# Row-wise norm sums, early weight loads and bias tables between passes at the head of a decoder step

## The chip, the cores and the metric

The kernel runs on one core of a Trainium2 chip. The metric is the time of one execution in device microseconds (us). The kernel before takes 2615.28 us, the median of three runs that lie between 2614.0 and 2616.84.

## The reference, cut to what matters

The program is one inference step of a two-layer decoder trunk (an even layer, then an odd one) for 256 prompt tokens and 64 sample tokens, 320 in all, with 2048 features. Only the head of the even layer is touched:

```python
def rms_norm(x, g):
    x32 = x.astype(jnp.float32)
    y = x32 * lax.rsqrt(jnp.mean(x32 * x32, axis=-1, keepdims=True) + EPS)
    return (y * g.astype(jnp.float32)).astype(x.dtype)

def even_layer(x, ...):
    z = rms_norm(x, norm_g) @ w_in              # (320, 2048) @ (2048, 13312)
    q, k, v, ga, glu, gb = split_cols(z, ...)
    ...                                         # dilated attention beside a convolution module
    return x + mix @ w_out, new_hists, new_conv
```

The attention adds a bias per head that depends on the bucketed distance: `rel_bias[t5_bucket(steps), heads]`. The kernel computes these biases once as small tables, each a product of the 32-row bias table (with one more row for the mask) and a constant one-hot matrix.

## The kernel before, in words

**Layout.** x comes in as rows (token on the partition) in `xrow`, 128 x 3 x 2048: two tiles of prompt tokens and one of 64 sample tokens. The projection needs it turned, as `xT`: 16 tiles of 128 features x 320 tokens. To keep single-precision accuracy every operand is split into a rounded part and a remainder: `xh` and `xl` (named xT_lo in the profile) for x, `w_hi` and `w_lo` for the weights.

**The projection** (`Proj`) runs over 26 groups of 512 output columns, each in four quarters of 512 input features. For a quarter TensorE does a first pass of 32 matmuls (`w_hi` with `xh` and `xl`, L322) and a second of 16 (`w_lo` with `xh`, L328), into four banks `zb`. ScalarE rounds the quarter's weights to `w_hi` (L361 or L365, into two buffers), VectorE subtracts (`w_lo`, L427). The sync engine's queue (SP) loads each quarter of 1 MB into one of four buffers, once TensorE has signalled that it is free (`freed`, and `tile_done` for the fourth): `sp.wait_ge(self.freed[q], ...)` ahead of the load at L295. These semaphores get their first counts in `Proj.pe`, thus where TensorE's program reaches the projection.

**Ahead of the projection**, in the order of TensorE's program: it waits for all of x (L540, L541), turns 16 tiles (L658; VectorE copies each, L725), sums the squares of `xT` over the partitions with a matmul by ones (L209), and makes 19 table jobs (L669), in two banks `rb` that ScalarE copies out and stores (L621, L623). Then ScalarE takes the root (L214), VectorE the reciprocal (L189) and for each tile the product with gain and root (L198); ScalarE rounds it (L218), VectorE subtracts (L195). ScalarE's first weight cast (L361) stands behind all 16 of its roundings, and TensorE's first matmul waits for it.

**GpSimd's queue** (POOL), strictly in order: the convolution's history and vectors (L557 to L560), the store of `xT` (L562), the 4 MB weight `pw` of the convolution's last product (L564, into the buffer `wide` that the one-hot matrix left), small copies (L566), the two large tables `toe_a` and `toe_c` that are spread out of the small ones from memory to memory (L582, L583), and then one copy of 0.96 MB of the attention cache for each pass of TensorE (L576).

**Names of the groups.** 0 to 3 are the inputs of the convolution (segment GLU), 4 and 5 its gate (GB, GB2), 6 and 7 the attention's gate (GA, GA2), 8 to 13 the queries (Q), 14 to 25 keys and values (K0 to K9). Ahead of group 4 TensorE turns the convolution's history (L679), ahead of group 8 new rows (L691); from group 8 on VectorE runs the convolution's taps beside the projection.

Of the kernel before, what the change touches and what calls it, by code (L numbers as in the profile page):

```python
# [16 lines left out]
P = 128  # L17
# [149 lines left out]
class Norm:  # L167

    def __init__(self, k, tag, xT, xn, gcol, ps, hi=None, lo=None):
        self.k, self.xT, self.xn, self.gcol, self.ps, self.hi, self.lo = k, xT, xn, gcol, ps, hi, lo
        self.sq = k.sb("sq" + tag, [P, 4, T])
        self.rs = k.sb("rs" + tag, [P, T])
        self.sq_ready, self.sq_used, self.root_done, self.chain, self.full, self.hi_made, self.ready = (
            k.sem(n + tag) for n in ("sq_ready", "sq_used", "root_done", "norm_chain", "xn_full", "xn_hi", "xn_ready"))

    def dve(self, dve, x_wait, free=None):

        k = self.k
        for t in range(KT):
            x_wait(dve, t)
            if t >= 4:
                dve.wait_ge(self.sq_used, t - 3)
            dve.tensor_tensor(self.sq[:, t % 4, :], self.xT[:, t, :], self.xT[:, t, :], ALU.mult).then_inc(self.sq_ready, 1)
        dve.wait_ge(self.root_done, 1)
        link = Chain(dve, self.chain)
        link(dve.reciprocal(self.rs[:, :], self.rs[:, :]))  # L189
        if free:  # L190
            free(dve)

        def lo(t):
            dve.wait_ge(self.hi_made, t + 1)
            dve.tensor_tensor(self.lo[:, t, :], self.xn[:, t, :], self.hi[:, t, :], ALU.subtract).then_inc(self.ready, 1)  # L195

        for t in range(KT):
            dve.scalar_tensor_tensor(self.xn[:, t, :], self.xT[:, t, :], self.gcol[:, t:t + 1], self.rs[:, :],  # L198
                                     ALU.mult, ALU.mult).then_inc(self.full if self.hi is not None else self.ready, 1)
            if self.hi is not None and t >= 2:  # L200
                lo(t - 2)
        if self.hi is not None:
            lo(KT - 2)
            lo(KT - 1)

    def pe(self, pe):
        for t in range(KT):
            pe.wait_ge(self.sq_ready, t + 1)
            pe.matmul(self.ps[:, 0:T], self.k.ones[:, :], self.sq[:, t % 4, :], start=(t == 0), stop=(t == KT - 1)  # L209
                      ).then_inc(self.sq_used, 1)  # L210

    def act(self, act):
        act.wait_ge(self.sq_used, KT)
        act.activation(self.rs[:, :], self.ps[:, 0:T], ACT.Sqrt, bias=self.k.eps[:, :], scale=1.0 / D).then_inc(self.root_done, 1)  # L214
        if self.hi is not None:
            for t in range(KT):
                act.wait_ge(self.full, t + 1)
                act.copy(self.hi[:, t, :], self.xn[:, t, :]).then_inc(self.hi_made, 1)  # L218


class Proj:
# [5 lines left out]
    def __init__(self, k, tag, w, rhs_hi, rhs_lo, banks, segs, zt=None, rows=None, row_banks=None, residual=None, after=None, scale=None):  # L227
# [17 lines left out]
        if rows is not None:  # L245
            self.rsb = k.sb("rows" + tag, [P, 3, GW])
            self.rows_done, self.rows_evac, self.rows_stored = (k.sem(n + tag) for n in ("rows_done", "rows_evac", "rows_stored"))
# [52 lines left out]
    def pe(self, pe, quarter_wait=None, before=None, inside=None, each=None):  # L300


# [4 lines left out]
        pe.sem_inc(self.hi_used, 2)  # L307
        for i, n, src, dst, rc, g0, r0 in self.segments():
# [3 lines left out]
            def group(it):  # L312
                for q in range(self.nq):
# [10 lines left out]
                    ins.then_inc(self.hi_used, 1)  # L324
                    pe.wait_ge(self.lo_ready, it * 4 + (4 * g0 + q + 3))
# [41 lines left out]
    def act(self, act, before=None, ahead=None, each=None):  # L367
# [36 lines left out]
        for seg in self.segments():  # L404
            i, n, last = seg[0], seg[1], seg[5] + seg[1] == self.n_groups
            if before and i in before:
                before[i](act)
            self.loop(act, seg, lambda it, first: group(it, seg, True, first), ahead, n - last, each)
            if last:
                group(n - 1, seg, False, (lambda q: each(n - 1, q)) if each else lambda q: None)  # L410
# [70 lines left out]
def block_even_in(nc, k):  # L481
# [5 lines left out]
    with k.scope():  # L487
# [16 lines left out]
        tab = y[0:CH, :, :].rearrange("p c t -> p (c t)")[:, 0:1024].rearrange("p (s n) -> p s n", s=2)  # L504
# [9 lines left out]
        x_loaded, g_loaded, tab_loaded, xt_stored = (k.sem(n) for n in ("x_loaded", "g1_loaded", "tab_loaded", "xt_stored"))  # L514
        consts_loaded, consts_set = k.sem("consts_loaded"), k.sem("consts_set")
        turned, xT_ready = k.sem("x_turned"), k.sem("xT_ready")
        tab_done, tab_evac = k.sem("tab_done"), k.sem("tab_evac")
        tab_stored = [k.sem(f"tab_stored{i}") for i in range(2)]
# [8 lines left out]
        norm = Norm(k, "1", xT, xT, gcol, nbank, hi=xh, lo=xl)  # L527

        GLU, GB, GB2, GA, GA2, Q, K0, K1, K2, K3, K4, K5, K6, K7, K8, K9 = range(16)
        proj = Proj(k, "1", k.w_in_even, xh, xl, banks,  # L530
                    [(4, Z_A, Z_A, None), (1, Z_GB, Z_GB, None), (1, Z_GB + GW, Z_GB + GW, None), (1, Z_GA, Z_GA, None),
# [3 lines left out]
                    zt=k.zt, rows=k.kv, row_banks=rbanks)  # L535
        with nc.Block() as block:
            @block.sync
            def _(sp):
                sp.dma_start(k.ident[:, :], k.c_ident).then_inc(consts_loaded, 16)
                sp.dma_start(xrow[:, 0:2, :], k.x_prompt.rearrange("(t p) n -> p t n", p=P)).then_inc(x_loaded, 16)  # L540
                sp.dma_start(xrow[0:NS, 2, :], k.x_sample).then_inc(x_loaded, 16)  # L541
                sp.dma_start(gcol[:, :], k.norm_even).then_inc(g_loaded, 16)
                sp.dma_start(onehot, k.c_onehot).then_inc(tab_loaded, 16)
                sp.dma_start(relb[0:NBUCK, :], k.rel_bias).then_inc(tab_loaded, 16)
                proj.sync(sp)
                sp.wait_ge(proj.z_stored, 16 * 27)
                sp.wait_ge(proj.rows_stored, 32 * 13)

            @block.gpsimd
            def _(pool):  # L550
                link = Chain(pool, consts_set)
                link(pool.memset(k.ones[:, :], 1.0))
                link(pool.memset(k.eps[:, :], EPS))
                link(pool.memset(relb[NBUCK:NBUCK + 1, :], 1.0))
# [25 lines left out]
                for i in range(2):  # L580
                    pool.wait_ge(tab_stored[i], 16 * len(jobs[i::2]))
                pool.dma_start(k.toe_a.rearrange("g h p n -> (g h) p n"), dram_ap(k.tab_a, P - 1, [(FW, NG * NH), (-1, P), (1, NP)])).then_inc(toe_stored, 16)  # L582
                pool.dma_start(k.toe_c, dram_ap(k.tab_c, P - 1, [(FW, CH), (-1, P), (1, NP)])).then_inc(toe_stored, 16)  # L583
# [4 lines left out]
                sent += send((4, 5, 6, 7))  # L588
                pool.wait_ge(c_evac, 4)
# [25 lines left out]
            def _(act):  # L615

                for n, (parts, m, width, dst) in enumerate(jobs):
                    act.wait_ge(tab_done, n + 1)
                    if n >= 2:
                        act.wait_ge(tab_stored[n % 2], 16 * (n // 2))  # L620
                    act.copy(tab[0:m, n % 2, 0:width], rbanks[n % 2][0:m, 0:width]).then_inc(tab_evac, 1)  # L621
                    act.wait_ge(tab_evac, n + 1)
                    act.dma_start(dst, tab[0:m, n % 2, 0:width]).then_inc(tab_stored[n % 2], 16)  # L623
                norm.act(act)
# [21 lines left out]
                proj.act(act, {GB2: glu_exp, K3: deviation, K4: silu_exps, K7: lambda e: gate_exps(e, 0), K8: lambda e: gate_exps(e, 1)})  # L646
                for i in range(2):
                    act.wait_ge(tab_stored[i], 16 * len(jobs[i::2]))

            @block.tensor  # L650
            def _(pe):
                pe.wait_ge(consts_loaded, 16)
                pe.wait_ge(x_loaded, 32)
                for t in range(KT):
                    if t >= 4:
                        pe.wait_ge(xT_ready, t - 3)
                    for j, m in enumerate((P, P, NS)):
                        ins = pe.transpose(banks[t % 4][:, j * P:j * P + m], xrow[0:m, j, t * P:(t + 1) * P], k.ident[0:m, 0:m])  # L658
                    ins.then_inc(turned, 1)
                pe.wait_ge(consts_set, 3)  # L660
                norm.pe(pe)
                pe.wait_ge(tab_loaded, 32)

                def tables(pe):
                    for n, (parts, m, width, dst) in enumerate(jobs):
                        if n >= 2:
                            pe.wait_ge(tab_evac, n - 1)
# [2010 lines left out]
```

## Time and profile before

| | |
|---|---|
| median of three runs | 2615.28 us |
| span of the profiled execution, first to last instruction | 2613.9 us |
| TensorE busy | 2340.0 us, 90% of the span |
| weight loads into TensorE | 2091.2 us, 80% |
| VectorE, ScalarE, GpSimd busy | 47%, 30%, 13% |
| mean granted TensorE clock | 0.941 of full speed |
| moved by DMA | 686.11 MB, mean 262 GB/s |

No time is given for the profiled execution beyond its span, so the 1.4 us between 2613.9 and 2615.28 are what lies around the span, or the spread of the runs. The page's row of 40 slices (65.3 us each) shows TensorE at 7 tenths in the first slice and at 9 or more in slices 2 to 9: the head of the program is the one place in the first half where this engine has less to do. In the rows below, "PEclk" is the clock that TensorE was granted, as a share of 2.4 GHz, and "DMA" the busy share of the core's 16 DMA engines. A row of a stretch reads: start:end, its length, then busy us (x instructions) of TensorE's matmuls (PE), its weight loads (PEld), VectorE (DVE), ScalarE (ACT) and GpSimd (POOL), the granted clock, the DMA share, GB/s.

### The profile page before, as it was taken

The numbers are of one execution on the slowest core, as the hardware profiler recorded it, in microseconds if no ns is written. First come the engines' busy times: TensorE is split into PE (matmuls) and PEld (weight loads), VectorE is DVE, ScalarE is ACT, GpSimd is POOL, SyncE is SP. The second block draws the span as 40 slices with busy tenths as digits, with TensorE's granted clock in tenths as the row PEclk, the third lists the DMA queues.
The fourth block names the chain that finished last, engine by engine and source line by source line (L and its number), as shares of the span: only waits on it lengthen the run. The fifth ranks groups of instructions, "written<-read, shape, count | busy, mean of one in ns | idle before, by whom it ended". The sixth has DMA issues, their size and how long they took to land. (4 is left out here: it accounts for less than half of the span.)

```text
span 2613.9 us, 49665 instructions
## 1 busy us (share of the span) xinstructions
PE 2340.0 (90%) x18794; PEld 2091.2 (80%) x18794; DVE 1241.1 (47%) x2259; ACT 771.1 (30%) x1144; POOL 340.8 (13%) x560
## 2 busy tenths in 40 slices
PE   7699999988999958999599999976999999877597
PEld 3699999988889936767499999974888888666497
DVE  2435599943536514434255337720334434427443
ACT  1433333333323312222133223311333333214233
POOL 0100100000000012222035011003000000003022
PEclk8899999999999979999899999997999999859799
DMA  4999989977759879999787999976654554323496
GB/s 118 326 316 325 310 292 311 315 249 248 269 227 332 307 266 350 396 393 397 272 326 272 341 337 369 324 259 161 208 197 161 174 180 143 128 85 114 152 341 209
DMA packets 246793, 686.11 MB, mean 262 GB/s; under 512 B 33701, under 2 KB 67021, under 8 KB 243259
## 3 DMA queue, kind: packets, MB, share of 16 engines
q1 hardware_dynamic: 194380, 397.65, 44.2%
q0 software_dynamic: 25680, 250.05, 26.7%
q10 hardware_dynamic: 26624, 36.91, 4.0%
q8 instruction: 75, 1.23, 0.2%
q14 instruction: 34, 0.28, 0.0%
HBM read 631.32 MB, written 250.80 MB: 337 GB/s over the span
## 5 line engine op out<-in xcount | busy, mean ns | idle before, releaser
L427 DVE TENSOR_TENSOR w_lo<-w,w_hi 128x2048 fp32r<-128x2048 f32 x180 | 419.1, 2337 | 266.0 <-ACT w_hi L365 252.2
L365 ACT CAST w_hi<-w 128x2048 fp32r<-128x2048 f32 x176 | 335.1, 1907 | 678.0 <-PE zb L322 258.3
L322 PE MATMUL zb<-xh,w_hi 128*128 128x320 f32 x1664 | 493.4, 310 | 23.9 <-ACT w_hi L361 20.6
L322 PE MATMUL zb<-xT_lo,w_hi 128*128 128x320 f32 x1664 | 491.2, 309 | 0.0
L322 PEld LDWEIGHTS zb<-xh,w_hi 128*128 128x128 f32 x1664 | 313.8, 189 | 25.2 <-ACT w_hi L361 20.7
L322 PEld LDWEIGHTS zb<-xT_lo,w_hi 128*128 128x128 f32 x1664 | 313.9, 189 | 0.2
L328 PE MATMUL zb<-xh,w_lo 128*128 128x320 f32 x1664 | 266.1, 312 | 15.5 <-DVE w_lo L427 15.5
L328 PEld LDWEIGHTS zb<-xh,w_lo 128*128 128x128 f32 x1664 | 252.5, 191 | 16.5 <-DVE w_lo L427 16.5
L1989 PE MATMUL hb<-xtc,cmp_w 128*128 128x254 f32 x1024 | 252.0, 383 | 0.7 <-ACT xtc L1920 0.7
L322 PE MATMUL zc<-xh,w_hi 128*128 128x320 f32 x704 | 208.4, 311 | 1.5 <-DVE xT L434 1.4
L322 PE MATMUL zc<-xl,w_hi 128*128 128x320 f32 x704 | 207.7, 310 | 0.0
L1989 PEld LDWEIGHTS hb<-xtc,cmp_w 128*128 128x128 f32 x1024 | 182.3, 191 | 22.1 <-issue 3.8
L1032 PE MATMUL kps<-ident,ka 128*128 128x128 f32 x832 | 138.2, 292 | 17.0 <-DMA ka<-in_cache_a_kv 17.0
L1920 ACT COPY xtc<-xrb 128x512 f32<-128x512 f32 x128 | 74.9, 585 | 250.3 <-PE xrb L1979 250.3
L576 POOL DMA_DIRECT2D out<-in_cache_a_kv x100 | 49.9, 499 | 720.2 <-PE zb L322 720.2
L1003 DVE COPY ktt<-kps 128x512 f32<-128x512 f32 x104 | 71.9, 692 | 147.3 <-PE kps L1032 147.3
L1032 PEld LDWEIGHTS kps<-ident,ka 128*128 128x128 f32 x832 | 91.6, 145 | 57.7 <-issue 39.7
L322 PEld LDWEIGHTS zc<-xh,w_hi 128*128 128x128 f32 x704 | 132.7, 189 | 2.1 <-issue 1.9
L322 PEld LDWEIGHTS zc<-xl,w_hi 128*128 128x128 f32 x704 | 132.6, 188 | 0.1
L328 PE MATMUL zc<-xh,w_lo 128*128 128x320 f32 x704 | 112.5, 313 | 3.3 <-DVE w_lo L427 3.3
L1003 ACT COPY ktt<-kps 128x512 f32<-128x512 f32 x104 | 60.9, 586 | 178.7 <-PE kps L1032 178.7
L328 PEld LDWEIGHTS zc<-xh,w_lo 128*128 128x128 f32 x704 | 106.9, 191 | 3.6 <-DVE w_lo L427 3.6
(413 smaller groups left out, 3480.5 us busy)
## 6 DMA issues: line engine op xcount, KB each, us to landing
out<-in_cache_a_kv POOLq DMA_DIRECT2D x144, 960.0 KB, 6.8
w<-in_w_in_even SPq DMA_DIRECT2D x104, 1024.0 KB, 7.9
ka<-in_cache_a_kv SPq DMA_DIRECT2D x24, 2048.0 KB, 19.3
va<-in_cache_a_kv SPq DMA_DIRECT2D x24, 2048.0 KB, 22.8
w<-in_w_in_odd SPq DMA_DIRECT2D x44, 1024.0 KB, 8.0
sel<-in_cache_c_kv SPq DMA_DIRECT2D x128, 256.0 KB, 5.1
out<-in_cache_a_kv POOLq DMA_DIRECT2D x32, 1008.0 KB, 6.7
raw<-in_cache_c_kv SPq DMA_DIRECT2D x120, 256.0 KB, 4.0
```

The lines of the kernel that those rows point to most:

```text
L322: ins = pe.matmul(self.banks[c][:, 0:T], self.hi[:, q % 2, j, c * P:(c + 1) * P], x[:, q * self.kq + j, :], start=(q == 0 and j == 0 and m ...
L328: ins = pe.matmul(self.banks[c][:, 0:T], self.lo[:, q, j, c * P:(c + 1) * P], self.xh[:, q * self.kq + j, :], start=False, stop=(q == self ...
L365: act.copy(self.hi[:, q % 2, :, :], self.wt[:, q % 4, :, :]).then_inc(self.hi_ready, 1)
L427: dve.tensor_tensor(self.lo[:, q, :, :], self.wt[:, q, :, :], self.hi[:, q % 2, :, :], ALU.subtract).then_inc(self.lo_ready, 1)
L576: pool.dma_start(*pieces[sent + n]).then_inc(copied, 16)
L1003: copy(ktt[:, q % 2, :], kps[q % 2][:, :]).then_inc(sem, 1)
L1032: ins = pe.transpose(kps[q % 2][:, j * P:(j + 1) * P], kt[g][:, r, h * HD:(h + 1) * HD], k.ident[:, :])
L1920: act.copy(xt[:, 2 * kv:2 * kv + 2, :, chunks:chunks + 2 * n].rearrange("p g l (u n) -> p u (g l) n", n=n), xr[:, :].rearrange("p (u c n) ...
L1989: ins = pe.matmul(hb[i][:, 0:CG * NCS], cmp.w1[:, i, l, :], xt[:, 2 * i:2 * i + 2, l % CS, l // CS:l // CS + NCS], start=(l == 0), stop=(l ...
```

## The change

x comes in four pieces of 512 columns, each with its own semaphore. A new class `RowNorm` stands in for `Norm`: the squares are summed along the rows as the pieces land, on ScalarE for the prompt tokens (with an accumulating output) and on VectorE for the sample tokens; the root is taken on a 128 x 3 column; three diagonal matrices and a matmul by ones spread it over the partitions. TensorE turns tiles 0 to 7 ahead of the first group and tiles 8 to 15 between the passes of its first two quarters. ScalarE copies the tiles out, into buffers that are otherwise idle then (`y`, `z`, `rows`), from which POOL stores x in three parts. The first counts of the weights' semaphores stand first in TensorE's program (`pe_open`). The 19 table jobs stand, three to a place, between the two passes of the first two quarters of groups 4 to 7. The first segment is cut into one group and a loop of three.

```diff
+    def squares_act(self, act, x_in, consts_set):
+        for c in range(4):
+            act.wait_ge(x_in[c], 32)
...
+            for j in range(2):
+                act.activation(self.junk[:, (2 * c + j) * GW:(2 * c + j + 1) * GW], self.xrow[:, j, c * GW:(c + 1) * GW], ACT.Square,
+                               accum_out=self.ss[:, j, c:c + 1]).then_inc(self.ss_act, 1)
+        act.wait_ge(self.total, 1)
+        act.activation(self.col[:, 0, :], self.col[:, 1, :], ACT.Sqrt, bias=self.k.eps[:, :], scale=1.0 / D).then_inc(self.rooted, 1)
...
+    def turn(self, pe, t):
+        if t >= 8:
+            pe.wait_ge(self.kept, t - 3)
+        for j, m in enumerate((P, P, NS)):
+            ins = pe.transpose(self.home[t][:, j * P:j * P + m], self.xrow[0:m, j, t * P:(t + 1) * P], self.k.ident[0:m, 0:m])
+        ins.then_inc(self.turned, 1)
...
+    def keep(self, act, t):
+        act.wait_ge(self.turned, t + 1)
+        act.copy(self.raw(t), self.home[t][:, 0:T]).then_inc(self.kept, 1)
...
+    def pe_open(self, pe):
         for q in range(self.nq - 1):
             pe.sem_inc(self.freed[q], 1)
         pe.sem_inc(self.tile_done, 4)
         pe.sem_inc(self.hi_used, 2)
...
                     ins.then_inc(self.hi_used, 1)
+                    if mid and i in mid and n == 1:
+                        mid[i](q)
                     pe.wait_ge(self.lo_ready, it * 4 + (4 * g0 + q + 3))
...
-                sp.dma_start(xrow[:, 0:2, :], k.x_prompt.rearrange("(t p) n -> p t n", p=P)).then_inc(x_loaded, 16)
-                sp.dma_start(xrow[0:NS, 2, :], k.x_sample).then_inc(x_loaded, 16)
+                for c in range(4):
+                    s = slice(c * GW, (c + 1) * GW)
+                    sp.dma_start(xrow[:, 0:2, s], k.x_prompt[:, s].rearrange("(t p) n -> p t n", p=P)).then_inc(x_in[c], 16)
+                    sp.dma_start(xrow[0:NS, 2, s], k.x_sample[:, s]).then_inc(x_in[c], 16)
...
-                pool.wait_ge(xT_ready, KT)
-                pool.dma_start(k.xt.rearrange("(k p) t -> p k t", p=P), xT[:, :, :]).then_inc(xt_stored, 16)
-                pool.wait_ge(tab_done, len(jobs))
-                pool.dma_start(pw[:, :, :], k.conv_pw_w.rearrange("(c p) n -> p c n", p=P)).then_inc(pw_in, 16)
+                for lo, hi, buf in ((0, 8, y[:, :, :]), (8, 12, proj.z[:, :, :]), (12, 16, rawx)):
+                    pool.wait_ge(norm.kept, hi)
+                    pool.dma_start(k.xt[lo * P:hi * P, :].rearrange("(k p) t -> p k t", p=P), buf).then_inc(xt_stored, 16)
+                pool.dma_start(onehot, k.c_onehot).then_inc(tab_loaded, 16)
...
+                def x_tiles(q):
+                    for t in range(4 * q, 4 * q + 4):
+                        if q:
+                            norm.keep(act, t)
+                        norm.make_hi(act, t)
+                    if q == 3:
+                        act.wait_ge(xt_stored, 48)
...
+                proj.pe_open(pe)
                 pe.wait_ge(consts_loaded, 16)
...
+                def tables(slot, q):
+                    if q >= 2:
+                        return
+                    slot += q
...
+                    for n, (parts, m, width, dst) in list(enumerate(jobs))[3 * slot:3 * slot + 3]:
+                        if n >= 3:
+                            pe.wait_ge(tab_evac, n - 2)
                         for heads, c, o, w in parts:
-                            ins = pe.matmul(rbanks[n % 2][0:m, o:o + w], relb[:, heads], onehot[:, c:c + w], start=True, stop=True)
+                            ins = pe.matmul(rbanks[n % 3][0:m, o:o + w], relb[:, heads], onehot[:, c:c + w], start=True, stop=True)
```

The sync engine's queue at the start of the program, before. `xrow` is x, `gcol` the norm's gain, `wide` the one-hot matrix, `w` the first quarter of the projection's weights; the ISA row is the wait for its buffer.

```order
L539 DMA ident<-in_c_ident 128x128
L540 DMA xrow<-in_x_prompt 128x2x2048
L541 DMA xrow<-in_x_sample 64x2048
L542 DMA gcol<-in_norm_even 128x16
L543 DMA wide<-in_c_onehot 33x7390
L544 DMA relb<-in_rel_bias 32x24
L272 UNCONDITIONAL_BRANCH
L272 ISA
L295 ISA
L295 DMA w<-in_w_in_even 128x4x512
```

The same queue at the same place, now (L583 to L588 are the loads of x and the gain, L323 the weights).

```order
L583 DMA ident<-in_c_ident 128x128
L586 DMA xrow<-in_x_prompt 128x2x512
L587 DMA xrow<-in_x_sample 64x512
L586 DMA xrow<-in_x_prompt 128x2x512
L587 DMA xrow<-in_x_sample 64x512
L586 DMA xrow<-in_x_prompt 128x2x512
L587 DMA xrow<-in_x_sample 64x512
L586 DMA xrow<-in_x_prompt 128x2x512
L587 DMA xrow<-in_x_sample 64x512
L588 DMA gcol<-in_norm_even 128x16
L300 UNCONDITIONAL_BRANCH
L323 DMA w<-in_w_in_even 128x4x512 x4
```

The one-hot matrix and the bias table have left this queue for POOL's, and the four weight loads of the first group stand right behind x.

TensorE's program between the last turned tile and the tables, before: all 16 tiles, then the sum of squares, then the tables, and only then the projection.

```order
L658 MATMUL zb<-ident,xrow 128x128 x2
L658 MATMUL zb<-ident,xrow 128x64
L209 MATMUL nb<-sq,ones 128x320 x16
L669 MATMUL rb<-wide,relb 8x384 x3
L669 MATMUL rb<-wide,relb 16x384
L669 MATMUL rb<-wide,relb 8x128 x3
L669 MATMUL rb<-wide,relb 8x8 x3
```

The same engine now, in the first quarter of the first group: the end of the first pass (L355), four tiles turned into the banks `rb` and `nb` (L220), and the second pass (L363).

```order
L355 MATMUL zb<-xh,w_hi 128x320
L355 MATMUL zb<-xT_lo,w_hi 128x320
L220 MATMUL rb<-ident,xrow 128x128 x2
L220 MATMUL rb<-ident,xrow 128x64
L220 MATMUL rb<-ident,xrow 128x128 x2
L220 MATMUL rb<-ident,xrow 128x64
L220 MATMUL rb<-ident,xrow 128x128 x2
L220 MATMUL rb<-ident,xrow 128x64
L220 MATMUL nb<-ident,xrow 128x128 x2
L220 MATMUL nb<-ident,xrow 128x64
L363 MATMUL zb<-xh,w_lo 128x320 x16
```

Eight of the 16 tiles moved from ahead of the projection into its first two quarters.

TensorE now, in the second quarter of group 4, from the end of the first pass to the start of the second, with buffer numbers: one place for tables.

```order
L355 MATMUL zb3<-xh1,w_hi1 128x320
L355 MATMUL zb3<-xT1_lo,w_hi1 128x320
L746 MATMUL rb0<-wide,relb 16x384
L746 MATMUL rb1<-wide,relb 8x128 x3
L746 MATMUL rb1<-wide,relb 8x8 x3
L746 MATMUL rb2<-wide,relb 8x128 x3
L746 MATMUL rb2<-wide,relb 8x8 x3
L363 MATMUL zb0<-xh1,w1_lo 128x320 x4
```

Before, no table stood in a group; now there are seven such places, in groups 4 to 7, the last with one job.

## Rows read from the trace of the kernel before

**Rows 1.** Stretches of the start: length, PE, PEld, DVE, ACT, POOL, clock, DMA, GB/s.

```profile
0.00:16.00 16.00, 0.00 (x0) 0.00 (x0) 0.00 (x0) 1.28 (x1) 4.80 (x15) 1.00 0.91 254
16.00:46.00 30.00, 28.37 (x88) 15.21 (x88) 15.38 (x32) 1.15 (x3) 1.20 (x1) 1.00 0.36 113
46.00:66.00 20.00, 19.32 (x109) 8.77 (x109) 0.00 (x0) 7.08 (x15) 0.00 (x0) 0.52 0.06 14
66.00:88.00 22.00, 1.37 (x5) 0.55 (x4) 16.38 (x34) 12.01 (x22) 7.50 (x11) 0.50 0.98 373
88.00:200.00 112.00, 112.00 (x755) 112.00 (x756) 36.28 (x16) 35.24 (x28) 5.39 (x11) 0.99 0.91 308
```

**Rows 2.** Timeline of the start: start us, us, engine line, operation [idle before, releaser].

```profile
16.25 14.71 PE L658 MATMUL zb<-ident,xrow 128*128 128x128 f32 x48 [16.25 <-DMA xrow<-in_x_sample]
...
65.98 59.22 SPq L295 DMA_DIRECT2D w<-in_w_in_even  x9
...
72.66 1.48 DVE L198 SCALAR_TENSOR_TENSOR xT<-xT,gcol,rs 128x320 f32<-128x320 f32 x3
...
76.64 0.49 DVE L195 TENSOR_TENSOR xT_lo<-xT,xh 128x320 fp32r<-128x320 f32 x1
...
85.77 1.89 ACT L361 CAST w_hi<-w 128x2048 fp32r<-128x2048 f32 x1
...
87.72 0.63 PE L322 MATMUL zb<-xh,w_hi 128*128 128x320 f32 x1 [20.63 <-ACT w_hi L361]
...
93.83 2.39 PEld L328 LDWEIGHTS zb<-xh,w_lo 128*128 128x128 f32 x16
```

**Rows 3.** Groups by line and shape: count, busy us, mean ns of one.

```profile
L2391 ACT ACTIVATION_READ_ACCUMULATOR scp<-scp,stpc 128x1 f32 x96 | 17.9, 187 | 0.0
L1956 ACT ACTIVATE s_sc<-s_sc,st_sc 128x512 f32<-128x512 f32 x24 | 17.0, 711 | 13.3 <-DVEq L2236 13.3
...
L2497 DVE TENSOR_SCALAR scp<-scp,stpc 128x128 f32<-128x128 f32 x32 | 7.6, 280 | 0.0
...
L214 ACT ACT_TABLE_LOAD x1 | 1.3, 1283 | 0.4 <-ACT y L621 0.4
```

**Rows 4.** DMA issues of the start: engine, count, KB each, median us to landing.

```profile
xrow<-in_x_prompt SPq DMA_DIRECT2D x1, 2048.0 KB, 11.2
xrow<-in_x_sample SPq DMA_DIRECT2D x1, 512.0 KB, 14.2
...
w<-in_w_in_even SPq DMA_DIRECT2D x4, 1024.0 KB, 13.8
...
toe_a<-tab_a POOLq DMA_DIRECT2D x1, 3072.0 KB, 31.6
toe_c<-tab_c POOLq DMA_DIRECT2D x1, 2048.0 KB, 40.1
```

**Rows 5.** Chain of waits: one first pass at full clock.

```profile
2485.01 4.69 PE zd L322 x32
```

**Rows 6.** ScalarE's timeline while tables are made, one row for each job.

```profile
47.76 0.49 ACT L621 COPY y<-rb 8x408 f32<-8x408 f32 x1 [0.45 <-PE rb L669]
...
57.69 0.49 ACT L621 COPY y<-rb 8x408 f32<-8x408 f32 x1 [0.94 <-PE rb L669]
59.41 0.57 ACT L621 COPY y<-rb 16x512 f32<-16x512 f32 x1 [1.23 <-PE rb L669]
61.11 0.57 ACT L621 COPY y<-rb 16x512 f32<-16x512 f32 x1 [1.13 <-PE rb L669]
```

**Rows 7.** Stretches around the turned history (204) and the new rows (331).

```profile
204.00:206.00 2.00, 1.81 (x14) 1.44 (x13) 1.61 (x5) 1.33 (x1) 0.00 (x0) 1.00 0.87 163
...
331.00:333.00 2.00, 2.00 (x9) 2.00 (x9) 2.00 (x9) 0.03 (x1) 0.00 (x0) 0.50 0.76 279
```

**Rows 8.** Weight loads of the whole run by their line, from issue to landing.

```profile
DMA to landing us min/median/max: 4.7/8.0/23.9
```

**Rows 9.** The stretch after the projection's last group.

```profile
925.00:935.00 10.00, 0.00 (x0) 0.00 (x0) 0.00 (x0) 0.07 (x1) 0.00 (x0) 0.61 0.33 121
```

More of the change, by code:

```diff
@@ L164, in stage_pieces @@
     return k.cache_pieces[lo:lo + PIECES[stage]]
[L167 to L174, printed above, removed]
-        self.rs = k.sb("rs" + tag, [P, T])
[L176 to L187, printed above, removed]
-        link = Chain(dve, self.chain)
[L189 to L218, printed above, removed]
@@ L307, in pe @@
         pe.sem_inc(self.hi_used, 2)
+    def pe(self, pe, quarter_wait=None, before=None, inside=None, each=None, mid=None, opened=False):
+        if not opened:
+            self.pe_open(pe)
         for i, n, src, dst, rc, g0, r0 in self.segments():
@@ L365, in make_hi, with act @@
         act.copy(self.hi[:, q % 2, :, :], self.wt[:, q % 4, :, :]).then_inc(self.hi_ready, 1)
-    def act(self, act, before=None, ahead=None, each=None):
+    def act(self, act, before=None, ahead=None, each=None, beside=None):
         if self.residual is None:
@@ L407, in act @@
                 before[i](act)
+            if beside and i in beside and n == 1:
+                group(0, seg, True, beside[i])
+                continue
             self.loop(act, seg, lambda it, first: group(it, seg, True, first), ahead, n - last, each)
@@ L578, in send @@
                     return n
[L580 to L583, printed above, removed]
                 sent += send((1, 2, 3))
@@ L588, in _ @@
                 sent += send((4, 5, 6, 7))
+                pool.wait_ge(tab_done, len(jobs))
+                pool.dma_start(pw[:, :, :], k.conv_pw_w.rearrange("(c p) n -> p c n", p=P)).then_inc(pw_in, 16)
+                for i in range(3):
+                    pool.wait_ge(tab_stored[i], 16 * len(jobs[i::3]))
+                pool.dma_start(k.toe_a.rearrange("g h p n -> (g h) p n"), dram_ap(k.tab_a, P - 1, [(FW, NG * NH), (-1, P), (1, NP)])).then_inc(toe_stored, 16)
+                pool.dma_start(k.toe_c, dram_ap(k.tab_c, P - 1, [(FW, CH), (-1, P), (1, NP)])).then_inc(toe_stored, 16)
                 pool.wait_ge(c_evac, 4)
@@ L650, in _ @@
+                for i in range(3):
+                    act.wait_ge(tab_stored[i], 16 * len(jobs[i::3]))
             @block.tensor
             def _(pe):
+                proj.pe_open(pe)
                 pe.wait_ge(consts_loaded, 16)
[L653 to L659, printed above, removed]
@@ L660, in _ @@
-                pe.wait_ge(consts_set, 3)
[L661 to L667, printed above, removed]
+                for t in range(7):
+                    if t % 4 == 0:
+                        pe.wait_ge(x_in[t // 4], 32)
+                    norm.turn(pe, t)
+                pe.wait_ge(consts_set, 3)
```

133 lines of the change are left out of this document (101 added, 32 removed).

## The prediction

> **What bounds the kernel now.** I read the page's slices first: TensorE is the busiest engine, and the first slice is its emptiest in the projection. Then the stretches of the start [rows 1]: from 88 to 200 us TensorE is busy in all 112.0 us at a clock of 0.99, so from there on it sets the pace; until 16 us it does nothing, and from 66 to 88 us it is busy for 1.37 of 22 us. The reader should also see the DMA column: 0.06 from 46 to 66 us, while nothing that the projection needs is being loaded. Third, the timeline [rows 2]: x is in at 16.25, the first weight load is issued at 65.98 only (its semaphore is given once TensorE has passed the tables), and the first matmul of the projection runs at 87.72, released by a weight cast that stands behind all 16 roundings of x. So the end of the program is set here by the date of the first projection matmul, and from then on by the instructions in TensorE's stream.
>
> **The opening, part by part.** What goes: the 16 turns and sums ahead of the norm, the tables, and the norm over all of x, all between 16.25 and 87.72. What stands there now is a chain from the last piece of x, which I put at the date of before, 16.25 [rows 2]. Two squares of 128x512 with an accumulator: the nearest row, an exponential of that shape, is 0.71 plus 0.19 for reading the accumulator, so 2 x 0.90 = 1.8 [rows 3]; the six earlier ones lie beside the loading. The root's table, 1.28 [rows 3], and the root on three columns, about 0.2 (the accumulator read is the nearest small one). VectorE's reciprocal and three diagonals, 4 x 0.28 = 1.1 [rows 3]. Three small matmuls and a copy, which no row shows: one turned tile, 14.71 / 16 = 0.92, plus a copy of 0.49, so 1.4 [rows 2]. Sum: 16.25 + 1.8 + 1.3 + 0.2 + 1.1 + 1.4 = 22.05. Then the first four tiles, which took from 72.66 to 76.64 + 0.49, 4.5 us [rows 2], hence 26.5. ScalarE must also cast the first weights (1.89 [rows 2]) ahead of the first rounding; that lies mostly beside the spreading of the root, and I add 0.5. First matmul: 27.0 in place of 87.72, **-60.7 us**.
>
> The bounds of this term. The prompt's part alone landed 11.2 after its issue, the sample's 14.2 [rows 4], issued half a microsecond later; if x lands 3.5 us sooner, the start is 23.5. If the four weight loads of 1 MB share the DMA engines with x instead of following it, 4.2 MB at the 373 GB/s of a full stretch [rows 1] are 11.2 us, and the start is 38.2. I stay near the first, since the weights are issued behind x on the same queue. The onehot matrix leaves this stretch, which helps; pieces of 2 KB rows beside the history's load on POOL's queue may hurt.
>
> **The first group.** It takes in eight turned tiles: 8 x 0.92 = **+7.4 us** [rows 2]. The other engines keep up by my count: for each quarter ScalarE has four copies and four roundings in turn with VectorE's products, about 1.55 a tile, so 6.2, plus the cast of 1.89, 8.1 in all; TensorE needs 4.69 for a first pass [rows 5], 3.7 for four tiles and 2.4 for a second pass [rows 2], 10.8 in the two quarters that turn tiles, and tiles of quarters 2 and 3 are ready 4 us ahead. ScalarE's new wait for the store of x stands ahead of its cast for group 1 and of the copies out of `zb`; the last tile is copied some 13 us before TensorE ends the group, and 0.65 MB at 373 GB/s take 1.8 plus latency. Cost nothing; without this cover the excess over 13 us is paid in full.
>
> **The tables in groups 4 to 7.** At half clock a job of 408 columns takes (57.69 - 47.76) / 7 = 1.42 and one of 512 takes 1.70 [rows 6]; the four of 384, by columns, 1.28. 8 x 1.42 + 5 x 1.70 + 4 x 1.28 + two small ones = 25.2 at the 0.50 of that stretch, **+12.6 us** at full clock. TensorE has no idle time there to hide them (112.0 of 112.0 in groups 0 to 3 [rows 1]), so nothing is taken off; the upper bound is 25.2, the lower about 11 if the wait for `w_lo` behind them goes. Their new waits are for copies by ScalarE that are some 5 us old by then.
>
> **The clock.** TensorE's granted clock fell to 0.52 in the stretch of the tables though it was busy for 19.32 of 20 us [rows 1], and it stood at 0.50 at 331 us after the new rows and a short wait; but it stayed at 1.00 through the turned history at 204 [rows 7]. A fall is dear: the first pass at 87.72 took 93.83 - 87.72 = 6.1 in place of 4.69 [rows 2, 5], so 1.4. There are nine new places of 2 to 4 us (two of turned tiles, seven of tables): 0 to 9 x 1.4 = 12.6. I take **+2.0**, nearer to the history row, which is the likest.
>
> Here a rule speaks against the change. The row first: TensorE turned tiles for 14.71 of the 30 us from 16 to 46, and the clock stood at 1.00 [rows 1, 2]. The Trainium skill, "TensorE: Matmul & The Clock Gate", section "Part 4: PE-mode transpose", holds that turning does not count as activity for the clock. By the rule the two places with turned tiles would lose 2 x 1.4 = 2.8, and the sum would be 0.8 higher than with my 2.0; by the row they lose nothing.
>
> **DMAs moved.** `pw`, `toe_a` and `toe_c`, 9 MB that were under way while the first groups' weights came, now come behind POOL's copies of group 7, thus into groups 8 to 10. A weight buffer is given back after its second pass and wanted three quarters later, 3 x 7.1 less the cast of 1.9, so a load has 19.4 us; the median is 8.0 [rows 8], and 13.8 while the same 9 MB were under way before [rows 4], with TensorE busy all the time from 88 us [rows 1]. Cost nothing, with up to 10 us if the slowest landing, 23.9 [rows 8], held for two groups: 2 x 4.5.
>
> **Sum.** -60.7 + 7.4 + 12.6 + 2.0 = -38.7. The profiled span of 2613.9 becomes 2575.2, and with the 1.4 us by which the median exceeds the span, 2576.6.
>
> **Rivals.** First, the clock falls at most of the nine places and stays down into the pass behind: 12.6 instead of 2.0, so 2587. For it speaks the stretch of tables [rows 1], against it the history [rows 7]. The Trainium skill, in the same page's "HAM oscillation" section, describes such a fall at every burst; no row here shows it at places this short.
>
> Second, weights late. Either the first quarter's weights and x share the engines (start 38.2, 11 us more, 2588) or the 9 MB slow two groups (2586). For it: a DMA share of 0.91 through groups 0 to 3 [rows 1]. Against it: x is first in its queue, and the same burst cost nothing before.
>
> Third, no change: the stage is held by its DMAs, and what TensorE gains comes back as a wait for copies at its end; 2615. For it again 0.91. Against it: after the last group the DMA engines are at 0.33 [rows 9], so the copies have no backlog.
>
> Fourth, slower: the burst in groups 8 to 11 holds the weight loads for longer than they have. Each microsecond above 19.4 is paid once a group; over four groups the gain is eaten from a landing of 19.4 + 38.7 / 4 = 29.1 on, and at 31 the kernel takes 2576.6 + 4 x 11.6 = 2623. For it: `toe_c` needed 40.1 to land and the copies of groups 8 to 11 now queue behind it [rows 4]. Against it: that is POOL's queue, and loads on SP's landed in 13.8 beside it.
>
> **How the numbers follow.** Forecast 0.65, its own range 2567 to 2583 (start 23.5 to 30, clock 0 to 5); clock rival 0.12; late weights 0.12; no change 0.05; slower 0.06. The range of 8 in 10 reaches from 2566 to 2593 and takes in the first two rivals. A measurement of this kernel can tell about 0.2%, 5 us, from no change: the first three cases are faster by more, 0.89.
>
> **What would show it.** Right: the first weight load issued before 10 us, the first L355 matmul between 24 and 30, group 1 some 37 us later, and 11 to 14 us of L746 in groups 4 to 7 with a clock of 1.00 around them. Wrong: idle time of TensorE in group 0 ahead of L355 put down to VectorE's remainder or a weight load; casts of groups 8 to 11 that wait for weights while TensorE stands; a stage end that is not 39 us earlier.

## The result, and the profile after

The changed kernel takes 2598.69 us (median of four runs, 2593.92 to 2599.85) beside 2616.06 for the kernel before on the same chip: a ratio of 0.9925, 95% interval 0.991 to 0.994. It is faster by 17 us where 39 were forecast, and lies outside the predicted range of 2566 to 2593. The profiled spans are 2598.1 and 2613.9, so the two traces differ by 15.8 us.

**The stretches of the head**, to be read beside [rows 1]; columns as there. The cuts fall on the first projection matmul (31.35) and on the ends of groups 0, 3, 7, 8 and 9, where an end is the date at which ScalarE issues the group's store (`zt<-z`).

```profile
16.00:31.35 15.35, 5.31 (x18) 3.26 (x19) 9.43 (x21) 11.13 (x24) 0.00 (x0) 1.00 0.92 311
31.35:66.38 35.03, 35.03 (x221) 33.13 (x222) 22.54 (x29) 17.90 (x32) 7.38 (x13) 1.00 0.60 202
66.38:151.01 84.63, 84.40 (x577) 84.16 (x575) 25.61 (x13) 28.02 (x24) 5.83 (x12) 1.00 0.93 316
151.01:282.24 131.23, 130.78 (x905) 121.51 (x906) 63.46 (x51) 47.79 (x53) 11.79 (x20) 1.00 0.85 291
282.24:315.95 33.71, 30.68 (x210) 29.89 (x208) 33.58 (x83) 9.34 (x8) 8.32 (x15) 1.00 0.97 358
315.95:368.21 52.26, 35.38 (x195) 34.45 (x194) 30.59 (x75) 8.90 (x8) 1.95 (x4) 0.80 0.80 294
```

TensorE is busy from 31.35 to 282 with next to nothing lost (0.7 of 250.9 us), tables and turned tiles included, at a clock of 1.00. Then, in the last row, group 9 takes 52.26 us: this one group gives back 24.1 us of the gain, since it took 28.15 before. TensorE works 35.38 of the 52.26 and waits for 16.9; the other 7.2 us of the loss are longer work, at a clock that stands at 0.80 over the group in place of 1.00 before.

**The start**, to be read beside [rows 2].

```profile
8.78 50.60 SPq L323 DMA_DIRECT2D w<-in_w_in_even  x7
...
21.08 0.63 ACT L191 ACTIVATE xT<-xrow 128x512 f32<-128x512 f32 x1 [0.99 <-DMA xrow<-in_x_sample]
...
22.44 1.28 ACT L194 ACT_TABLE_LOAD   x1
23.73 0.30 ACT L194 ACTIVATE rscol<-rscol,eps 128x3 f32<-128x3 f32 x1
...
25.10 1.51 PE L227 MATMUL nb<-rsdiag,ones 128*128 128x128 f32 x6 [5.70 <-DVE rsdiag L211]
...
31.35 0.60 PE L355 MATMUL zb<-xh,w_hi 128*128 128x320 f32 x1 [3.17 <-issue]
```

The first weight load is issued at 8.78 instead of 65.98. The last piece of x is in at 21.08 (16.25 before), and from there to the first matmul it is 10.27 us; 10.75 were forecast.

**What holds group 9**: the waits from 282 to 368 us (us in total, times, longest), then the time from issue to landing of all weight loads (beside [rows 8]).

```profile
ACT w_hi L400 <- DMA w<-in_w_in_even: 50.3, 5, 16.3
DVE w_lo L465 <- ACT w_hi L400: 21.7, 4, 11.1
...
PE zb L355 <- ACT w_hi L400: 16.6, 3, 9.4
```

```profile
DMA to landing us min/median/max: 4.9/8.0/42.2
```

ScalarE's cast waits for weights, VectorE for the cast, TensorE for both. The slowest landing is 42.2 us and lies in this stretch. The 23.9 of [rows 8] lies elsewhere, among the first four loads, issued from 65.98 on; from 280 to 420 us the slowest landing before was 12.8. GpSimd's queue shows what else is under way:

```profile
280.17 0.91 POOL L632 DMA_DIRECT2D wide<-in_conv_pw_w  x1
281.13 1.66 POOL L635 DMA_DIRECT2D toe_a<-tab_a  x1
282.79 1.06 POOL L636 DMA_DIRECT2D toe_c<-tab_c  x1
...
289.90 0.52 POOL L622 DMA_DIRECT2D out<-in_cache_a_kv  x1
299.18 0.51 POOL L622 DMA_DIRECT2D out<-in_cache_a_kv  x1 [8.76 <-PE zb L355]
306.22 0.49 POOL L622 DMA_DIRECT2D out<-in_cache_a_kv  x1 [6.53 <-PE zb L355]
```

In the kernel before, the same queue at the burst's old place, and what it moved from 66 to 88 us (packets, MB, share of the 16 engines):

```profile
73.99 1.64 POOL L582 DMA_DIRECT2D toe_a<-tab_a  x1 [1.80 <-DMA tab_hw<-y]
75.62 1.06 POOL L583 DMA_DIRECT2D toe_c<-tab_c  x1
122.59 0.51 POOL L576 DMA_DIRECT2D out<-in_cache_a_kv  x1 [45.91 <-PE zb L322]
```

```profile
q0 software_dynamic: 1069, 4.31, 49.6%
```

There `toe_c` landed 40.1 us after its issue [rows 4], at 115.7, and the first copy of the cache went out at 122.59: no cache copy stood behind the burst (the 9.4 MB of `pw`, `toe_a` and `toe_c`). Now the first copy follows 7 us behind it and one more comes with every pass. So the two places are not alike, and the forecast had taken the one for the other.

**The moved stretches.** The line of all table matmuls (instructions, shortest/median/longest ns, first and last start) and the four tiles turned inside the first quarter:

```profile
L746 PE MATMUL rb<-wide,relb x118: 166/267/599, 158.3 to 257.9; 33*8 33x128 f32 x48, 33*8 33x8 f32 x48, 33*16 33x512 f32 x10, 33*8 33x384 f32 x6
```

```profile
37.57 1.73 PE L220 MATMUL rb<-ident,xrow 128*128 128x128 f32 x9
39.23 0.64 PE L220 MATMUL nb<-ident,xrow 128*128 128x128 f32 x3
39.80 2.62 PE L363 MATMUL zb<-xh,w_lo 128*128 128x320 f32 x16
```

Four tiles take 39.80 - 37.57 = 2.2 us. The tables are read from the group lengths, before and after: 32.73 and 36.09 (group 4), 28.02 and 33.54, 28.16 and 33.10, 28.16 and 28.50 (group 7), together 14.2 us.

### The profile page after: what moved, and what is told of

It reads as the page before. It is cut to its first block and busy times, and to the rows that moved or that the text cites. A ratio compares the mean times of both kernels' runs of the same rounds, so it can differ in the third digit from the quotient of the medians.

```text
span 2598.1 us, 49581 instructions
## 1 busy us (share of the span) xinstructions
PE 2325.7 (90%) x18768; PEld 2085.6 (80%) x18768; DVE 1232.8 (47%) x2240; ACT 780.2 (30%) x1176; POOL 337.8 (13%) x565
## 3 DMA queue, kind: packets, MB, share of 16 engines
q0 software_dynamic: 25808, 251.03, 27.1%
## 5 line engine op out<-in xcount | busy, mean ns | idle before, releaser
L355 PE MATMUL zb<-xh,w_hi 128*128 128x320 f32 x1664 | 498.1, 313 | 24.3 <-ACT w_hi L400 20.1
L355 PE MATMUL zb<-xT_lo,w_hi 128*128 128x320 f32 x1664 | 495.3, 311 | 0.0
L355 PEld LDWEIGHTS zb<-xh,w_hi 128*128 128x128 f32 x1664 | 317.9, 191 | 26.7 <-issue 24.9
L355 PEld LDWEIGHTS zb<-xT_lo,w_hi 128*128 128x128 f32 x1664 | 316.7, 190 | 0.2
L363 PE MATMUL zb<-xh,w_lo 128*128 128x320 f32 x1664 | 265.6, 311 | 15.1 <-DVE w_lo L465 15.1
L363 PEld LDWEIGHTS zb<-xh,w_lo 128*128 128x128 f32 x1664 | 251.0, 190 | 18.8 <-DVE w_lo L465 16.2
L355 PE MATMUL zc<-xh,w_hi 128*128 128x320 f32 x704 | 208.0, 310 | 3.5 <-ACT w_hi L400 2.1
L355 PE MATMUL zc<-xl,w_hi 128*128 128x320 f32 x704 | 207.2, 309 | 0.0
L355 PEld LDWEIGHTS zc<-xh,w_hi 128*128 128x128 f32 x704 | 132.3, 188 | 4.4 <-issue 4.2
L355 PEld LDWEIGHTS zc<-xl,w_hi 128*128 128x128 f32 x704 | 132.3, 188 | 0.1
L363 PE MATMUL zc<-xh,w_lo 128*128 128x320 f32 x704 | 112.0, 312 | 3.3 <-DVE w_lo L465 3.3
L363 PEld LDWEIGHTS zc<-xh,w_lo 128*128 128x128 f32 x704 | 106.4, 190 | 3.6 <-DVE w_lo L465 3.6
## 6 DMA issues: line engine op xcount, KB each, us to landing
ka<-in_cache_a_kv SPq DMA_DIRECT2D x24, 2048.0 KB, 16.7
```

Source lines behind the costliest of these rows:

```text
L355: ins = pe.matmul(self.banks[c][:, 0:T], self.hi[:, q % 2, j, c * P:(c + 1) * P], x[:, q * self.kq + j, :], start=(q == 0 and j == 0 and m ...
L363: ins = pe.matmul(self.banks[c][:, 0:T], self.lo[:, q, j, c * P:(c + 1) * P], self.xh[:, q * self.kq + j, :], start=False, stop=(q == self ...
```

## The experiments

For all kernels the same account, in us against the kernel before, each from one profiled run. "Group 9" is its length; the next column is how much earlier the last group of the projection ends (922.75 before). Three more parts of the span follow: from there to the first score matmul of the attention (17.22 before), the attention to the first matmul of its output projection (359.87), and all the rest (1314.06). The four differences add up to that of the span. e1 and e5 were timed four times, the other experiments once.

| kernel | first matmul | group 9 | projection ends | wait behind it | attention | rest | span |
|---|---|---|---|---|---|---|---|
| changed | 31.35 | 52.26 | -14.6 | -0.9 | +4.8 | -5.2 | -15.8 |
| e1, spreads late | 29.16 | 28.15 | -38.4 | -1.1 | +3.9 | -3.5 | -39.1 |
| e2, no copies in groups 8 to 11 | 28.85 | 28.70 | -39.7 | -2.5 | +5.6 | +1.9 | -34.6 |
| e3, 4 KB packets | 30.33 | 28.16 | -28.4 | +20.5 | +7.1 | +0.6 | -0.2 |
| e4, x first | 24.86 | 55.09 | -17.9 | -1.1 | +10.5 | -3.3 | -11.8 |
| e5, e1 and e4 | 25.36 | 28.15 | -39.2 | -1.2 | +6.5 | -2.4 | -36.3 |
| e6, e1 with weights opened late | 35.95 | 28.15 | -30.9 | +1.8 | +8.8 | -3.5 | -23.8 |
| e7, before with the burst moved | 88.34 | 44.82 | +15.9 | -0.9 | +4.1 | -0.9 | +18.2 |
| e8, 15 KB packets | 28.38 | 34.75 | -35.9 | +1.0 | +6.6 | -5.2 | -33.5 |
| e9, `pw` late | 30.42 | 32.68 | -28.7 | -1.2 | +5.9 | -4.3 | -28.3 |

**e1: the two spreads behind group 19.**

```diff
-                pool.dma_start(k.toe_a...)   # and toe_c, with their waits, ahead of send(range(8, 20))
+                pool.dma_start(k.toe_a...)   # the same, behind send(range(8, 20))
```

> Edit: the two table spreads toe_a and toe_c (5 MB) go from behind group 7 to behind the copies of group 19; pw (4 MB) stays. In the changed kernel group 9 takes 52.3 us between its two stores of z instead of 28.2, with weight loads landing up to 42.2 us after their issue; from there on it is 15 us ahead of the kernel before instead of 37.6. Theory A (the 9 MB burst itself takes the DMA engines' turns from the weights) and theory B (the cache copies that pile up behind the burst do, since each of their packets is 61 KB and holds an engine for about 2.4 us, against 0.085 us for a 2 KB packet of weights) both expect group 9 at 28 to 31 us and a time of 2574 to 2580, as long as group 20 (67 us, DMA half idle) hides the 5 MB. A third theory, that the loss comes from the later start of the convolution's taps on VectorE and not from DMA, expects group 9 still above 45 us and 2598.

Measured: 2578.36 us (2576.51 to 2585.32), ratio 0.9865, interval 0.9839 to 0.989. Group 9 is back at 28.15, and from 280 to 420 us the slowest landing is 14.9. The mended kernel stands 1.8 us above the forecast time. What was lost in group 9 was lost to the burst with the spreads in it; `pw` alone, with copies behind it, costs nothing there. The third theory is out, since group 9 recovers with the taps left where they were.

**e2: the burst stays, the 16 cache copies of groups 8 to 11 are left out** (that part of the cache isn't written).

```diff
-                sent += send(range(8, 20))
+                sent += 16
+                sent += send(range(12, 20))
...
-                pool.wait_ge(copied, 16 * sent)
+                pool.wait_ge(copied, 16 * (sent - 16))
```

> Leaves the 16 cache copies of groups 8 to 11 out altogether (16 of 176 copies of the cache are missing in the output); pw, toe_a and toe_c stay where the change put them. Theory A (the burst itself starves the weights): group 9 still takes 43 to 52 us, time 2590 to 2599. Theory B (the copies piled up behind the burst do): group 9 at most 33 us, weight loads land within 25 us, time 2575 to 2582.

Measured: 2580.89 us, group 9 at 28.70, the slowest landing from 280 to 420 us at 19.0. The burst alone, without copies behind it, costs 0.5 us: it takes both.

**e7: the burst's place alone, in the kernel before.**

```diff
-                pool.dma_start(pw[:, :, :], ...)   # and toe_a, toe_c: ahead of the projection
                 sent += send((4, 5, 6, 7))
+                pool.dma_start(pw[:, :, :], ...)   # and toe_a, toe_c, with their waits
```

> The kernel before, with one edit only: the load of pw and the two large tables' spreading moved from ahead of the projection to behind the copies of group 7. If the burst with copies behind it starves the weights wherever it stands, group 8 or 9 takes 20 to 27 us more, a weight load takes 39 to 43 to land, and the time is 2616 + 24 = 2640 (less 0 to 4 for weights that land sooner at the start). Rival: the burst alone is harmless, as it was at its old place, and the stall of group 9 needs the rest of the change (stores of x, tables in groups 4 to 7, an emptier head): group 9 at 28.2 and 2612 to 2617.

Measured: 2633.71 us, group 9 at 44.82 (+16.7), the slowest landing at 32.5, in this stretch. Nothing else of the change is needed for the stall; its size is smaller here than the 20 to 27 expected.

**e3 and e8: the same bytes in smaller packets.**

```diff
-                            pool.dma_start(*pieces[sent + n]).then_inc(copied, 16)
+                            dst, src = (v.rearrange("m n -> (m n)").rearrange("(i j n) -> j i n", j=4, n=3840) for v in pieces[sent + n])
+                            pool.dma_start(dst, src).then_inc(copied, 16)
```

e3 has `j=2, n=1024`, thus 240 packets of 4 KB to a copy; e8 has 64 of 15 KB, and the kernel as changed 16 of 60 KB.

> All copies stay at their places, but each of the 100 copies of this stage is written with rows of 1024 elements in two interleaved halves (2 x 120 x 1024), so that its packets are 4 KB instead of 61 KB. Theory A (the burst): nothing changes, group 9 at 45 to 52 us, time near 2598. Theory B (packet size of the copies behind the burst): the weights get a turn after every 4 KB, group 9 at most 36 us, time 2576 to 2584. In the other groups about 28.2 us either way.

> The changed kernel with each cache copy cut into 64 packets of 15 KB in place of 16 of 60 KB; the earlier cut into 4 KB made GpSimd's own queue stand for 30 us at a time and is no clean test. Same bytes, same burst. If what starves the weights is the length of a copy's packet, which a DMA engine finishes before it turns to the weights, the weights' queue moves more than the 3.57 MB of 316 to 350 us (about 4.5), their slowest landing falls from 42 to 20 to 28 us, group 9 to 28 to 36, and the time is 2578 to 2586. Rival: the amount queued decides, whatever its packets: the weights' queue again moves 3.4 to 3.8 MB, the landing stays at 38 to 44, group 9 at 48 to 54, and the time at 2594 to 2600.

e3 took 2615.43 us, far from what was expected, with group 9 at 28.16. Its GpSimd queue stood for some 30 us at a time before it could issue, and the burst left at 317 instead of 280:

```profile
285.43 1.03 POOL L623 DMA_DIRECT2D out<-in_cache_a_kv  x1 [6.01 <-PE zb L355]
316.90 0.92 POOL L633 DMA_DIRECT2D wide<-in_conv_pw_w  x1 [30.44 <-issue]
...
892.93 0.94 POOL L654 DMA_DIRECT2D gate<-y  x1 [30.39 <-issue]
893.87 4.09 POOL L623 DMA_DIRECT2D out<-in_cache_a_kv  x4
```

Behind the last group it paid 20.5 us for that, and 7 and 6 in groups 5 and 10. The queue's packets went from 25,808 to 216,208 with 0.7 MB more, so many are tiny ones that came with the finer cut; that made it no clean test of packet size, and e8 was built for it. e8 takes 2582.14 us, group 9 34.75, the slowest landing 23.6. From 316 to 350 us the queues (q0 GpSimd's, q1 SP's with the weights: packets, MB, share of the 16 engines) read, in the changed kernel:

```profile
q0 software_dynamic: 867, 7.59, 60.3%
q1 hardware_dynamic: 1797, 3.57, 28.4%
```

in e8:

```profile
q0 software_dynamic: 2285, 8.03, 61.6%
q1 hardware_dynamic: 2210, 4.39, 35.9%
```

and in e1, where the burst was `pw` alone:

```profile
q1 hardware_dynamic: 2568, 5.12, 46.5%
q0 software_dynamic: 145, 3.99, 33.3%
```

A group loads four quarters of 1.05 MB in 28.16 us, thus 5.06 MB in these 34 us. e1 gets 5.12; the changed kernel 3.57, and so falls short by 30%; e8 4.39 though q0 has as much to move. With shorter packets of the copies the weights get a larger part here: of the 24.1 us 17.5 are gone.

Two things limit this reading. In the 34 us before, from 282 to 316, the changed kernel's queue q0 moved the burst itself, in packets of 3.6 KB on average, and the weights got no more beside those:

```profile
q0 software_dynamic: 2247, 8.07, 63.3%
q1 hardware_dynamic: 1689, 3.36, 28.2%
```

So long packets aren't the only thing that leaves the weights short; what e8 shows is that they keep them short in the 34 us behind. And where no burst runs, the finer cut is worse for the weights: from 100 to 280 us their median landing is 14.1 us in e8 and 7.8 in the changed kernel. It costs nothing there; the groups are as long in both.

The Trainium skill, "DMA: Bandwidth & Descriptors", section "Queues, rings and completion order", has each DMA engine take turns between queues, one packet at a time. The gain from 3.57 to 4.39 MB goes the way of that rule; the 3.36 MB beside short packets and the longer landings of e8 show that by itself it doesn't give the weights' part.

**e9: a smaller burst.** `pw` (4 MB) is loaded behind group 11 instead.

> The changed kernel with the 4 MB load of pw moved behind the copies of group 11, so that the burst of group 8 is 5.2 MB in place of 9.4; the two spreading copies stay. If the weights lose by the amount that is queued, the stall shrinks in proportion or more: the slowest landing is 25 to 32, group 9 takes 28 to 41 (0 to 13 of the 24 us left), and the time is 2576 to 2590. Rival: pw is read into the on-chip memory like the weights and harmless, while the two memory-to-memory spreads with copies behind them do the damage: group 9 stays at 48 to 54 and the time at 2594 to 2600.

Measured: 2587.33 us, group 9 at 32.68, the slowest landing at 23.9; groups 8, 12 and 13 lose 2.4, 3.3 and 1.4 against the changed kernel. A burst of 5.2 MB costs 4.5 in group 9 where 9.4 MB cost 24.1, so the loss falls by more than in proportion. That a load costs nothing while it is late by less than the buffers hold would explain this; it was not measured apart.

**e4: GpSimd's small loads behind the three stores of x.**

```diff
+                # the three stores of x (pool.wait_ge(norm.kept, hi) ...) moved here
                 for i in range(2):
                     pool.dma_start(hrow[:, i, :], ...).then_inc(h_in, 16)
-                # from here, behind hrow, taps and the vectors
```

> On GpSimd's queue the convolution's history, taps and vectors (1.1 MB, much of it in very small pieces) are loaded behind the three stores of x instead of at the program's start. In the changed kernel x was complete at 21.1 us instead of the 16.25 that I took, and the first matmul came at 31.35 instead of 27.0. Theory C (these loads take turns from x on the DMA engines): the last piece of x is in by 17 and the first matmul of the projection at 27.5 or earlier. Rival D (the sync engine's eight issues, the last at 7.6 us, and the 2 KB rows set it): the last piece stays at 19 or later, the first matmul at 29.5 or later. The rest as in the changed kernel, group 9 at about 52 us, time 2593 to 2599.

Measured: 2603.78 us, above the range expected. The last piece of x is in at 14.6 and the first matmul at 24.86, as expected: 1.1 MB of small loads had shared the DMA engines with x. Groups 1 and 5 pay 1.0 and 1.5 of it back. The attention is 5.7 longer than in the changed kernel, more than the opening gained at the end of the projection.

**e6: e1, with `pe_open` behind the first eight tiles instead of first of all.**

> The tables spread late as in the first mend, but the weights' semaphores get their first counts only after the first eight tiles, as late as the order of the program before would have it. If the early opening is worth what the forecast's chain says, the weights are issued at about 27, land 5 to 8 later, and the cast takes 1.9: first projection matmul at 35 to 38 and 2578.4 + 7 = 2585. Rival: four 1 MB weight loads beside x are what delays its last piece from 16.3 to 21.1; then x is in at 16 to 17 here, the tiles are turned 4 to 5 earlier, the first matmul runs at 31 to 33, and the time is 2578 to 2581.

Measured: 2591.77 us, first matmul at 35.95, 6.8 later than in e1. The weights are issued at 25.54 and the cast waits 7.18 us for them:

```profile
25.54 31.61 SPq L323 DMA_DIRECT2D w<-in_w_in_even  x6
```

```profile
30.77 1.90 ACT L396 CAST w_hi<-w 128x2048 fp32r<-128x2048 f32 x1 [7.18 <-DMA w<-in_w_in_even]
```

The last piece of x is in at 19.35, and in e1, with the weights beside it, at 18.90: sharing with the weights is not what delays x. Opening the buffers first is worth about 7 us at the projection's end (38.4 against 30.9); the other 7.8 between these two profiles lie in the wait behind the projection (2.9) and the attention (4.9).

**e5: both mends.** The edits of e1 and e4 together.

> Both mends together: the two large tables spread behind group 19, and GpSimd's small loads (history, taps, vectors) issued behind the three stores of x. If the two losses are separate (copies piled up behind the burst in groups 8 and 9; x sharing the DMA engines with GpSimd's small loads), both gains stand: first projection matmul at 24 to 26, group 9 at 28.2, and 2578.4 - 31.35 + 24.9 + 2 (groups 1 and 5 grew by 1.2 and 1.5 with the small loads behind the stores) = about 2574, range 2570 to 2577, ratio to the kernel before 0.984. Rival: what the earlier start gains is given back in the attention stage behind the projection, where the DMA engines are at 0.95 of the time: then the projection ends 4 earlier than with the first mend alone, and the time stays at 2578, ratio 0.986.

Measured: 2577.87 us (2575.65 to 2579.97), ratio 0.9847, interval 0.9815 to 0.9878, beside 0.9865 for e1: no difference that these intervals show. The first matmul is 3.8 earlier than in e1, but groups 1, 5 and 15 lose 1.1, 1.5 and 1.7 and the projection ends 0.8 earlier; the rival was right that nothing arrives at the end, though most is lost earlier than it said. e1 and e5 are the two fastest versions, by some 38 us over the kernel before.

## Why the prediction was wrong

**The step that failed is "DMAs moved": "Cost nothing, with up to 10 us".** It cost 24.1 us in group 9. The step rested on a landing of "13.8 while the same 9 MB were under way before [rows 4], with TensorE busy all the time from 88 us". But the 13.8 is the median of four loads, issued from 65.98 on, while TensorE was waiting anyway; the 23.9 that gave the 10 us is the slowest of the same four. GpSimd's queue moved 4.31 MB from 66 to 88 us, of 8.2 MB that all queues moved there (22 us at 373 GB/s [rows 1]). What was left of the burst then ran beside TensorE at work until 115.7 and cost nothing, but no cache copy went out until it had landed. At its new place TensorE is at work from the start, and copies follow at once. e7 shows the place alone to cost 16.7, e2 that it takes the copies, e8 that 17.5 of the 24.1 take their long packets, e9 that it takes the size.

The slower rival named the place ("the copies of groups 8 to 11 now queue behind it") and was turned down with "that is POOL's queue, and loads on SP's landed in 13.8 beside it": two queues, but the same 16 DMA engines, of which q0 took 60.3% and q1 28.4%. Its price was spread over four groups of 31 us landings; it was paid in one, with landings up to 42.2. The forecast's own sign of being wrong, casts of groups 8 to 11 that wait for weights while TensorE stands, is what the waits show.

**The rest of the sum came out, in part by luck.** At the end of group 8 the changed kernel is 39.05 us ahead (355.00 - 315.95), where -38.7 was forecast; but the terms are off by up to 4.3 us and cancel:

| term | forecast | measured | from |
|---|---|---|---|
| start | -60.7 | -56.4 | first matmul 31.35 in place of 87.72 |
| turned tiles in group 0 | +7.4 | +4.5 | 35.03, 30.53 before (118.25 - 87.72) |
| tables in groups 4 to 7 | +12.6 | +14.2 | the four lengths above |
| clock | +2.0 | 0 | 1.00 in all rows to 316 us |
| new rows in group 8 | 0 | -1.5 | 33.71, 35.20 before |

*Start.* The chain was right to 0.5 us; the input to it was wrong. x lands at 21.1 in place of 16.25, and without GpSimd's small loads beside it at 14.6 (e4). These loads ran beside x in the kernel before too, issued from 1.78 to 5.7 us. What is new is that x comes in eight loads with rows of 2 KB, the last issued at 7.55 in place of 1.90; from 0 to 16 us the sync engine's queue moved 2.12 MB in place of 2.96, GpSimd's 1.1 MB both times. Whether the short rows or the later issue give way to the small loads was not tested apart. The forecast had named these loads ("may hurt") and given them no price; the upper bound of 38.2 covered it for another reason, the weights, which e6 excludes. The start varied from 28.4 to 31.35 among the six runs with this opening unaltered (e1, e2, e3, e8, e9 and the changed kernel).

*Turned tiles.* 0.92 us a tile was read where TensorE turned tiles at the head of the program; between passes four took 2.23, 0.56 each. *Tables.* Halving the duration at half clock was too kind; 96 of the 118 matmuls in the line above are short (128 or 8 columns), which may not halve, but that was not measured apart. *Clock.* The fall that the rule on turning foretold did not come: the rows stand at 1.00 through group 0 and groups 4 to 7, and the pace agrees: behind the turned tiles (from 42.26 us) and behind the first tables (from 162.79) the matmuls of the next first pass start 0.15 us apart from its beginning. The Trainium skill, "TensorE: Matmul & The Clock Gate", section "Part 4: PE-mode transpose", says that turning doesn't count as busy in the same way; two places of 2.2 us between full passes cost no clock here, and the 1.4 us at each that the forecast drew from it did not come.

**Behind the projection.** Each kernel's attention is 3.9 to 10.5 us longer than the 359.87 of the one profile of before, e7's too, which differs from before in the burst alone. The DMA engines are at 0.94 to 0.96 of the time there. Whether the kernel before is lucky there in its profiled run, or an earlier arrival meets other transfers, was not settled; e7 arrives later and is longer too. It doesn't touch the 24.1 us.

## What to carry to other kernels

Before a block of transfers is moved, look at what ran beside it at the old place: whether the engine that sets the pace was waiting there, and what its queue held behind it. A load on another queue is no protection, since all queues share the DMA engines; compare the MB that each queue moves in the stretch with what the consumer needs in it, and move part of the block elsewhere. Splitting long packets helped beside the full queue here (e8), but lengthened the landings elsewhere. Judge each gain at the next stage's end too: the 6.5 us (e4) and 3.8 us (e5) by which x in time brought the first matmul forward were not there at the end of the program.

## What the runs showed of the hardware

Packet length has a part in how two queues share the DMA engines: with copies in packets of 60 KB on the other queue, behind a burst, the weights' 2 KB packets got 3.57 MB in 34 us, and 4.39 with packets of 15 KB. Cutting a copy finer has a price: with 64 packets to a copy the weights' median landing away from the burst rose from 7.8 to 14.1 us, and with 240 packets of 4 KB GpSimd stood for 30 us at an issue.

TensorE's very first pass of the projection runs slow though the clock column says 1.00. The first projection matmuls of the changed kernel, after a wait, and some later ones:

```profile
31.75 0.47 PE L355 MATMUL zb<-xT_lo,w_hi 128*128 128x320 f32 x1
32.02 0.47 PE L355 MATMUL zb<-xh,w_hi 128*128 128x320 f32 x1
32.28 0.47 PE L355 MATMUL zb<-xT_lo,w_hi 128*128 128x320 f32 x1
...
36.09 0.31 PE L355 MATMUL zb<-xh,w_hi 128*128 128x320 f32 x1
36.24 0.31 PE L355 MATMUL zb<-xT_lo,w_hi 128*128 128x320 f32 x1
36.39 0.31 PE L355 MATMUL zb<-xh,w_hi 128*128 128x320 f32 x1
```

They stand 0.27 us apart, then 0.15, and the pass takes 6.22 instead of 4.69 [rows 5], while the stretch from 31.35 reads 1.00. In the kernel before, the first pass took 6.1 [rows 2] with the same steps of 0.27 us, and there the column stood at 0.50 while they lasted. So the column can read 1.00 while the pace is that of half the clock; why, no run shows. The turned tiles look alike: 0.92 us each at the head of both kernels, where the column reads 1.00 too, and 0.56 between full passes. Since both kernels pay for the slow first pass, the comparison loses nothing by it.
